# Attention scores contracted over 64 rows, two heads issued alternately, with one unpadded query copy

## The diff under test

The queries had two copies, each zero outside one head's 64 rows, so that a score matmul ran over all 128 rows. Now there is one copy without zeros, and each score matmul names the 64 rows of its head on both sides. The loops are turned round: for the second 128 queries and then for the first, the two heads take turns group by group, and write units that lie in different PSUM banks. The units are handled in the order 0, 2, 1, 3 (before 0, 1, 2, 3) by DVE and ACT. Two ACT copies of 64 rows become one of 128 rows, and two zero fills at the start go.

```diff
+UNITS = (0, 2, 1, 3)
...
-        qT = mid[:, 0:2 * NG * T].rearrange("p (j g t) -> p j g t", j=2, g=NG)
+        qT = mid[:, 0:NG * T].rearrange("p (g t) -> p g t", g=NG)
...
-                for j in range(2):
-                    rows_j = slice(j * HEAD_DIM, (j + 1) * HEAD_DIM)
-                    act.activation(qT[rows_j, j].rearrange("p g t -> p (g t)"), banks(0, NG * T)[rows_j], ACT.Copy,
-                                   scale=float(HEAD_DIM) ** -0.5).then_inc(aq_ev, 1)
+                act.activation(qT.rearrange("p g t -> p (g t)"), banks(0, NG * T), ACT.Copy,
+                               scale=float(HEAD_DIM) ** -0.5).then_inc(aq_ev, 1)
...
-                for u in range(4):
-                    act.wait_ge(as_ready, 4 * i + u + 1)
+                for n, u in enumerate(UNITS):
+                    act.wait_ge(as_ready, 4 * i + n + 1)
...
-            for j in range(2):
-                dve.memset(qT[(1 - j) * HEAD_DIM:(2 - j) * HEAD_DIM, j], 0.0).then_inc(zeros_ready, 1)
...
-                for u in range(4):
+                for n, u in enumerate(UNITS):
...
-                    if u == 2:
+                    if n == 2:
                         normalise(0)
-                for u in range(1, 4):
-                    normalise(u)
+                for n in range(1, 4):
+                    normalise(n)
...
-                for u in range(4):
-                    j, t = u // 2, 1 - u % 2
+                for t in (1, 0):
                     span = (t + 1) * P
                     for g in range(NG):
-                        ins = mm(s_cols(u)[:, g * span:(g + 1) * span], qT[:, j, g, t * P:(t + 1) * P],
-                                 kT[:, g, 0:span], True, True)
-                    ins.then_inc(as_done, 1)
+                        for j in range(2):
+                            rows_j = slice(j * HEAD_DIM, (j + 1) * HEAD_DIM)
+                            ins = mm(s_cols(2 * j + 1 - t)[:, g * span:(g + 1) * span],
+                                     qT[rows_j, g, t * P:(t + 1) * P], kT[rows_j, g, 0:span], True, True)
+                            if g == NG - 1:
+                                ins.then_inc(as_done, 1)
                 quad(3 * i + 2, W_A, 2, values, range(1, CH))
-                for u, normed in ((0, 1), (2, 3), (1, 3), (3, 4)):
-                    pe.wait_ge(ap_norm, 4 * i + normed)
+                for n, u in enumerate(UNITS):
+                    pe.wait_ge(ap_norm, 4 * i + n + 1)
```

## The computation

```python
s = jnp.einsum('brhnqc,brhnkc->brhnqk', qb, kk,
               preferred_element_type=jnp.float32) * (Dh ** -0.5)
bias = -slopes[:, None, None, None] * (rel * dilation).astype(jnp.float32)
s = jnp.where(valid, s + bias, -jnp.inf)
m = jnp.max(s, axis=-1, keepdims=True)
p = jnp.exp(s - m)
den = jnp.sum(p, axis=-1, keepdims=True)
```

## Baseline

| | |
|---|---|
| time, median of 3 (lowest to highest) | 863.87 us (863.74 to 864.25) |
| span of the profiled execution (the profile gives it no other time) | 863.5 us |
| PE busy | 815.8 us, 94% |
| DVE busy | 269.3 us, 31% |
| ACT busy | 260.9 us, 30% |
| DMA moved | 255.88 MB, mean 296 GB/s |

### Profiler output for the unedited kernel

One profiled execution on the slowest core, in us unless ns is written; L12 is line 12 of the kernel. 1 busy time (PEld: TensorE's weight loads), 2 busy tenths in 40 slices (PEclk: granted clock), 3 DMA queues, 4 the chain that ended last, 5 costly groups with the idle time before them and its releaser, 6 DMA issues.

```text
span 863.5 us, 13256 instructions
## 1 busy us (share of the span) xinstructions
PE 815.8 (94%) x4850; PEld 541.3 (63%) x4851; DVE 269.3 (31%) x480; ACT 260.9 (30%) x362; POOL 13.4 (2%) x25
## 2 busy tenths in 40 slices
PE   3999999999999998699999999999999999999996
PEld 3999999999999986554434434443443444344342
DVE  6676576666653554500000100100010010001001
ACT  4354444565644333212112202211220221122021
POOL 3000000000000000000000000000000000000000
PEclk9999999999999999589999999999999999999999
DMA  7543635587865558859999999999999999999801
GB/s 212 154 121 106 182 103 152 171 247 254 256 217 177 186 191 339 376 198 384 399 404 414 421 412 418 428 413 409 416 417 413 417 429 411 404 416 408 331 1 49
DMA packets 101658, 255.88 MB, mean 296 GB/s; under 512 B 7296, under 2 KB 68864, under 8 KB 93056
## 3 DMA queue, kind: packets, MB, share of 16 engines
q1 hardware_dynamic: 101344, 255.36, 78.3%
q10 hardware_dynamic: 288, 0.17, 0.1%
HBM read 254.45 MB, written 1.05 MB: 296 GB/s over the span
## 4 chain that ended last, share of the span: by engine, by line
PE 92%; ACT 2%; DVE 2%; issue 2%; DMA 1%; DVEq 0%; SPq 0%; ACTq 0%
PE ps L1001 90%; ACT work L671 1%; DMA gain<-in_g_mix 1%; PE ps L1271 1%; ACT work L579 1%; DVE hn L708 0%; PE ps L1014 0%; ACT work L644 0%; PE ps L1080 0%; PE ps L1104 0%; DVE hn L995 0%; DVE hn L883 0%; DVE split L684 0%; DVE hT L716 0%; SPq L336 0%
## 5 line engine op out<-in xcount | busy, mean ns | idle before, releaser
L1001 PE MATMUL ps<-ring,work 128*64 128x512 f32 x960 | 212.0, 594 | 8.5 <-ACT work L671 6.4
L1001 PEld LDWEIGHTS ps<-ring,work 128*64 128x64 f32 x960 | 76.2, 137 | 136.4 <-issue 135.7
L684 DVE TENSOR_TENSOR split<-ring,split 128x768 fp32r<-128x768 f32 (+2 forms) x132 | 120.8, 933 | 91.9 <-ACT split L533 91.3
L1001 PE MATMUL ps<-hT,split 128*128 128x256 f32 x1152 | 143.0, 287 | 1.9 <-DVE hT L716 1.9
L533 ACT ACTIVATE split<-ring 128x768 fp32r<-128x768 f32 (+2 forms) x132 | 107.2, 825 | 120.0 <-PE ps L1001 86.9
L1001 PEld LDWEIGHTS ps<-hT,split 128*128 128x128 f32 x1152 | 141.4, 195 | 3.0 <-issue 2.4
L1001 PE MATMUL ps<-split,hT 128*128 128x256 f32 (+2 forms) x672 | 106.4, 316 | 0.0
L1001 PEld LDWEIGHTS ps<-split,hT 128*128 128x128 f32 x672 | 98.1, 190 | 4.4 <-issue 0.5
L985 DVE TENSOR_TENSOR work<-work,ps 128x512 f32<-128x512 f32 x16 | 11.0, 688 | 257.4 <-PE ps L1001 257.4
L1001 PEld LDWEIGHTS ps<-work,hn 128*128 128x128 f32 x512 | 60.9, 199 | 15.5 <-issue 15.5
L1001 PE MATMUL ps<-work,gatedT 128*128 128x512 f32 x136 | 69.0, 616 | 0.0
(11 more groups left out here) (160 smaller groups left out, 535.4 us busy)
## 6 DMA issues: line engine op xcount, KB each, us to landing
ring<-in_w_gate SPq DMA_DIRECT2D x18, 2048.0 KB, 10.5
ring<-in_w_up SPq DMA_DIRECT2D x17, 2048.0 KB, 12.3
ring<-in_w_down SPq DMA_DIRECT2D x46, 512.0 KB, 9.3
ring<-in_w_in SPq DMA_DIRECT2D x96, 192.0 KB, 3.2
ring<-in_w_down SPq DMA_DIRECT2D x16, 1024.0 KB, 10.4
ring<-in_w_in SPq DMA_DIRECT2D x96, 128.0 KB, 2.9
ring<-in_w_in SPq DMA_DIRECT2D x32, 256.0 KB, 3.3
oRT_slot<-in_w_gate SPq DMA_DIRECT2D x3, 2048.0 KB, 8.8
```

The lines of the kernel that those rows point to most:

```text
L684: dve.tensor_tensor(split[:, s, 1, 0:n], raw(s, n), split[:, s, 0, 0:n].bitcast(F32), ALU.subtract).then_inc(lo_ready, 1)
L1001: return pe.matmul(o, lhsT=l, rhs=r, start=start, stop=stop, skip_group_check=shared)
```

## Timing with the edit

New time over old: 0.9956, so close to no change.

The changed kernel takes 860.7 us (median of 7, 857.56 to 861.42), the kernel before, timed beside it, 863.78 us (863.18 to 864.99). The ratio is 0.9956 with a 95% interval of 0.9943 to 0.9969: 0.44% faster, about 3.1 us. The span of the profiled execution is 859.7 us, against 863.5 us.

The account below looks back on a forecast made before the run. PE was taken to set the pace in and behind attention. Each pair gains 0.4 to 0.48 us of ACT's wait, four pairs 1.6 to 1.9 us, carried to the end: 862.2 us, range 860.6 to 864.0.

Parts of the forecast that it names:

- The burst: Score matmuls on PE in each attention pair: row halves overlap, so the 4.09 us burst shrinks by about 1.9 us.
- Most of it turned into waiting: In each attention pair, PE runs ahead into a longer wait for ACT; the pair gains 0.4 to 0.48 us, not 1.9.
- DVE starts no earlier: Softmax in the pair: the first unit still needs three matmuls in sequence, so DVE starts at about 75.2 us as before.
- ACT's former idle time: ACT's 0.48 us wait for PE's transposes, before copying the probabilities, goes; the values product starts at about 85.95, not 86.43.
- The sum: Over the attention pairs: four pairs give 1.6 to 1.9 us, and the gain should carry to the end.
- The other side: Score matmuls: row halves do not overlap, first unit 0.85 us later, four pairs lose 1.4 us: 865.3 us; slower over 0.2%: 0.09.
- The pause that it feared: On PE, a pause at each change of the array's shape would add to the 1.4 us loss; no size given.
- the saved ACT copy and the fills are worth nothing: The saved ACT copy and the zero fills lie in idle time, so dropping them gains nothing.
- The chances: Whole kernel: faster by over 0.2% 0.43, within 0.2% 0.48, slower by over 0.2% 0.09.

## Review

### Why the prediction came out as it did

**The main cause.** Two score matmuls on 64 rows each, one on either half of the array, run side by side; on zero-padded 128 rows they did not. The burst of the 12 score matmuls of a pair of heads fell from 4.09 to 2.23 us. With the contraction put back to 128 rows, and with it the padded queries, their two fills and the second ACT copy (one head's matmuls behind the other's, the new unit order kept), the burst took 4.09 us and the kernel 863.65 us, ratio 0.9995; with 64 rows and the heads in the same order it took 2.77 us and the kernel 861.0 us, and as changed 860.7 us. The Trainium skill's page "TensorEngine Tiling (Array Packing)", section "Tiling Modes", says that different tiles can run loads and matmuls in parallel; the trace agrees, with 4.09 / 2.23 = 1.83 times the pace.

**The burst, right.** The forecast was 1.9 us less a pair; 1.86 us was measured. Its reason was that matmuls on half the array's columns overlap, because their records last 594 ns and follow by 0.22 us (two records make one f32 matmul). That alone does not show two halves at work: full-height score records last 379 ns and follow by 0.22 us too. What shows it is the pace per column: the full-height burst streams 12 records of 256 and 12 of 128 columns in 4.09 us, 0.89 ns a column, and the 960 records of 512 columns take 212.0 us, 0.43 ns a column.

**Most of it turned into waiting, right.** The forecast was that DVE starts no earlier, that ACT's softmax work, and the two weight splits ahead of its copies of the transposed probabilities, end when they did, and that a pair gains only ACT's former idle time, 0.4 to 0.48 us. In the first three pairs the gain was 0.5 us, DVE started 1.60 us behind the burst's start against 1.49, and PE's wait for ACT's copies rose from 0.38 to 1.28 us. With these copies moved ahead of the two splits the wait for ACT was gone, and the kernel took 858.12 us. That shows that the order of ACT's queue held back 2.78 us of the 5.0 us that the bursts had lost and the pairs had not gained; behind it PE still waited 0.47 us a pair, for DVE's copy of the values.

**The sum, wrong in one term.** "Four pairs give 1.6 to 1.9 us" took one pair for all four; the four gave 2.47 us. In the last pair the splits that stand before the copies belong to retention's first projection, whose chunks are 512 columns wide, not 768. The timeline of ACT there before the change shows it:

```profile
151.31 1.14 ACT L533 ACTIVATE split<-ring 128x512 fp32r<-128x512 f32 x2
153.36 1.51 ACT L579 ACTIVATE work<-ps 128x768 f32<-128x768 f32 x2 [0.91 <-PE ps L1080]
```

The two splits took 1.14 us, not 1.56, so ACT idled for 0.91 us, not 0.48, and all of that could be gained. The last pair gave 0.95 us, the other three 0.5 us each. The forecast had read the second pair alone.

**The rest of the measured gain.** The medians differ by 3.1 us, 0.6 more than the pairs give. The two compared traces differ by 3.8 us: 2.47 in the pairs, and 1.19 already ahead of the first scores, where the matmuls of the kernel before ran at 415 ns until about 23 us and those of the changed kernel at 283 to 287 ns from the start. Executions differ there with the same code: with only ACT's later copies moved, the same matmuls ran at 428 ns from 17.3 to 20.3 us. Executions differ again around the routing stage. The changed kernel, and the same with the zero fills put back, stand within 0.2 us of one another at the last attention product (151.35 and 151.54 us) but end at 859.7 and 857.1 us. From 345 to 380 us they show (PE, PEld, DVE, ACT, POOL busy, granted clock, DMA share, GB/s), the changed kernel first:

```profile
345.00:380.00 35.00, 26.31 (x130) 19.08 (x130) 9.99 (x44) 5.91 (x11) 0.00 (x0) 0.68 0.66 268
```

```profile
345.00:380.00 35.00, 26.32 (x143) 17.69 (x143) 9.89 (x44) 6.09 (x11) 0.00 (x0) 0.75 0.74 298
```

Both means lie between the two levels, 1.2 and 2.4 GHz; with 0.75 less of the stretch was at the lower one, and 143 matmul records lie in it instead of 130. The two quickest of the seven executions of the changed kernel, 857.56 and 858.55 us, are also those with the higher mean clock, 0.989 and 0.986. The other five, at 0.981 or 0.982, have a median of 861.33 us, 2.45 us below the kernel before, close to the 2.47 us that the pairs give. Where the clock of an execution is on record, 0.986 or more came in 7 of 26 executions with 64-row scores and in 1 of 37 with 128 rows. So the change may make a short low stretch more likely; no run shows why, and the clock does not order all the times (with the fills back, 0.984 went with 862.2 to 862.3 us and 0.981 with 860.87).

**The other side did not come.** The forecast of 865.3 us rested on halves that do not overlap. They do, and even with one head's matmuls behind the other's the kernel took 861.0 us. The pause that it feared at each change of the array's shape is small: the burst starts 2.18 us behind the first values chunk, before the change 2.09. The forecast that the saved ACT copy and the fills are worth nothing held for the fills (860.95 us with them back); the ACT copy was not tried alone, and PE is not seen waiting for it before or after.

**The chances.** Slightly more weight stood on "within 0.2%" than on "faster", because the sum stopped at 1.9 us, 0.22%. With the last pair's 0.91 us from its own line the same sum is 2.1 to 2.4 us, 0.24 to 0.27%, and "faster" the likelier outcome. The time of 860.7 us fell into the range given, near its lower end, but the gain of 3.1 us is nearly twice the 1.7 us forecast, and the sum had no term for the 0.6 us that do not come from the pairs.

### What to carry to other kernels

When a tight burst on one engine gets shorter, look for the next engine's idle time just before the step that the first engine waits for: that idle time, not the burst, is the gain, and what stands ahead of that step in the other engine's queue is the next thing to move. Read every turn of a loop that is peeled or ends in other work: here the last pair gave twice what the others gave. And a zero-padded contraction costs more than the zeros: here it took the whole height of the array, so a neighbour that could run beside it had to queue.

### What the runs showed of the hardware

The two halves of the array overlap without being issued alternately: with the three score matmuls (six records) of one head and then those of the other, 11 records lay in or reached into one stretch of 0.54 us where the full height had 4 at the same point in the burst or 7 with its shorter matmuls, and the burst took 2.77 us against 4.09. The Trainium skill's page "TensorE: Matmul & The Clock Gate", Part 3, has matmuls start and end strictly in program order. The second head's first record would then start behind the first head's last, which started 1.18 us into the burst; the trace has a second row of starts from 0.54 us on, while the first head's go on. That does not fit, and here the measurement decides.

The matmuls of the first projection ran at 415 or 283 ns in stretches whose granted clock the trace gives as 1.00 in both cases, so this column does not show a slow start. The slow ones have no clock record at all: the first record of the trace begins at 23.3 us in the kernel before, where its matmuls become quick, and at 15.9 us in the changed one, whose projection starts at 17.36 us.
